# A reordered opening in a two-layer hybrid attention kernel on eight cores

**Profile.** One profiled execution on the slowest core, in us unless ns is written; L12 is line 12 of the kernel. 1 busy time (PEld: TensorE's weight loads), 2 busy tenths in 40 slices (PEclk: granted clock), 3 DMA queues, 4 the chain that ended last, 5 costly groups with the idle time before them and its releaser, 6 DMA issues.

```text
span 1077.3 us, 20857 instructions; the slowest of 8 cores (1070.1 to 1077.4 us)
## 1 busy us (share of the span) xinstructions
...
## 2 busy tenths in 40 slices
...
DMA packets 41298, 74.53 MB, mean 69 GB/s; under 512 B 8880, under 2 KB 17328, under 8 KB 41200
## 3 DMA queue, kind: packets, MB, share of 16 engines
...
## 4 chain that ended last, share of the span: by engine, by line
PE 57%; ACT 13%; DVE 11%; issue 8%; DMA 5%; POOL 4%; SPq 1%; DVEq 0%; POOLq 0%; ACTq 0%
PE pp L794 12%; PE pp L946 10%; PE pp L982 9%; ACT pt L1173 7%; PE pp L860 6%; PE pp L744 4%; PE pp L765 4%; PE pp L703 3%; DMA wo<-w_ada 2%; PE pp L660 2%; ACT junk L1043 2%; PE pp L680 2%; DMA xb<-xs 2%; DVE R L1324 2%; DVE R L1229 1%
## 5 line engine op out<-in xcount | busy, mean ns | idle before, releaser
L1173 ACT ACTIVATE pt<-pp 128x1024 bf16<-128x1024 f32 x448 | 454.7, 1023 | 251.8 <-PE pp L946 233.7
L794 PE MATMUL pp<-xn,wi 128*128 128x512 bf16 x672 | 168.7, 385 | 2.2 <-DVE mixf L1353 1.1
L946 PE MATMUL pp<-qg,kv 64*128 64x512 bf16 x576 | 118.7, 409 | 45.9 <-ACT pt L1173 43.6
L982 PE MATMUL pp<-kv,pt 128*128 128x65 bf16 x2304 | 125.1, 199 | 6.2 <-ACT pt L1173 3.1
L982 PEld LDWEIGHTS pp<-kv,pt 128*128 128x128 bf16 x2304 | 89.9, 100 | 76.9 <-issue 73.3
L1707 POOL TENSOR_TENSOR xb<-R,xb 128x512 f32<-128x512 f32 x60 | 77.3, 1293 | 93.4 <-DVE R L1443 93.2
L946 PEld LDWEIGHTS pp<-qg,kv 64*128 64x128 bf16 x576 | 27.9, 93 | 153.3 <-ACT pt L1173 92.8
L1627 POOL TENSOR_SCALAR ss<-ss 128x8 f32<-128x8 f32 x42 | 10.2, 243 | 227.7 <-DVE ss L1269 227.5
L794 PEld LDWEIGHTS pp<-xn,wi 128*128 128x128 bf16 x672 | 58.9, 99 | 57.9 <-issue 3.0
L1634 POOL TENSOR_TENSOR rs<-ss,half 128x8 f32<-128x8 f32 x42 | 70.8, 1685 | 8.7 <-POOL ss L1627 8.4
L1700 POOL TENSOR_TENSOR mixf<-R 128x512 bf16<-128x512 f32 (+1 forms) x16 | 18.4, 1152 | 158.5 <-DVE R L1406 158.5
...
## 6 DMA issues: line engine op xcount, KB each, us to landing
...
```

Of the source, the lines that this page charges most:

```text
L794: mm = first(e.matmul(banks[b], lhsT=wi[:, k, FEATS[name]:FEATS[name] + 128], rhs=xn_of(t)[:, k, :], start=(k == 0), stop=(k == 7)))
L946: mm = e.matmul(banks[st + ab], lhsT=KT[64 * ab:64 * ab + 64, kt * 128:(kt + 1) * 128], rhs=q[64 * ab:64 * ab + 64, j, :], start=True, sto ...
L982: mm = e.matmul(banks[4 + ab][:, 66 * i:66 * i + 65], lhsT=pt[:, idx % NPT, ab * 512 + i * 128:ab * 512 + (i + 1) * 128], rhs=V[:, vt, ab, ...
L1173: e.activation(out=pt[:, idx % NPT, :], in_=pp[:, st * 512:(st + 2) * 512], func=AF.Exp, scale=0.125)._wait_ge(*at("st", a, idx)).then_inc ...
```

**Old kernel.**

| what | value |
|---|---|
| median of 3 runs | 1081.34 us (1080.52 to 1084.97) |
| the profiled execution's own time | 1079.03 us |
| its span on the page (slowest core) | 1077.3 us |
| cores' spans | 1070.1 to 1077.4 us |
| TensorE busy | 81% |
| ScalarE busy | 59% |
| VectorE busy | 50% |
| GpSimd busy | 33% |
| DMA share, 0 to 45 us | 0.89 |
| TensorE busy, 92 to 120 us | 16.43 of 28.00 us |

**Task.**

```python
def _layer(x, mod, ...):
    shift, scl, gate = jnp.split(mod, 3, axis=-1)
    xn = _rmsnorm(x, norm_g) * (1 + scl) + shift
    proj = xn @ w_in
    q, k, v, z_a, h_c, b_c, c_c, z_c, u_p, z_p = jnp.split(proj, SPLIT_IDX, axis=-1)
    q = _rmsnorm(q.reshape(B, n, N_HEADS, HEAD_DIM), q_g)
    k = _rmsnorm(k.reshape(B, n, N_KV_HEADS, HEAD_DIM), k_g)
    ...
    q = _apply_rope(q, angs)
    k_all = jnp.concatenate([_apply_rope(k, angs), ctx_k], axis=1)
    ...
    attn = _attend(q, k_all, v_all) * jax.nn.silu(z_a)
    conv = b_c * _short_conv(c_c * h_c, conv_w, conv_b) * jax.nn.silu(z_c)
    pool = _pool_mix(u_p, pool_w, pool_scale) * jax.nn.silu(z_p)
    out = jnp.concatenate([attn, conv, pool], axis=-1) @ w_out
    return x + gate * out, k, v
```

**Change tried.** The program's list is reordered. In the opening the second group's `S` moves behind the first group's `N`, the first group's `S` ahead of `WQ`, and `Y` of the first group up; the gate weights are asked for in `WQ` behind the query weights, where they were asked for in `WF`; the rows of the third and fourth group are asked for once the query weights have landed. In the stages behind the opening, units of the same kinds are moved by a few places (not shown). A new kind of unit, `NT`, is allowed for and nowhere used.

```diff
-    (None, [("MA", 0, 0, 0), ("WQ", 0), ("S", K0[0]), ("S", K0[1]), ("MA", 0, 0, 1), ("MA", 0, 1, 0), ("MA", 0, 1, 1), ("MA", 0, 2, 0),
-        ("MA", 0, 2, 1), ("MT", 0, 0), ("MT", 0, 1), ("Y", K0[0]), ("MA", 0, 3, 0), ("XE", K0[0]), ("MA", 0, 3, 1), ("N", K0[0], 0), ("MT", 0, 2),
-        ("MT", 0, 3), ("N", K0[0], 2), ("N", K0[0], 1), ("N", K0[0], 3), ("Y", K0[1]), ("KX", K0[0]), ("N", K0[1], 0), ("N", K0[1], 1),
-        ("KV", K0[0], 0), ("N", K0[1], 2), ("N", K0[1], 3), ("RM", K0[1]), ("RM", K0[0]), ("KV", K0[1], 0), ("WF", 0), ("KX", K0[1]), ("XE", K0[1]),
-        ("KV", K0[1], 1), ("KV", K0[0], 1), ("KC", K0[0]), ("KC", K0[1]), ("KT", K0[0]), ("Q", S0[0], 0), ("KT", K0[1]), ("Q", S0[0], 1),
-        ("RM", S0[0]), ("QC", S0[0], 0), ("QC", S0[0], 1), ("Z", S0[0], 0), ("Z", S0[0], 1), ("RL", K0[3]), ("Z", S0[0], 2), ("Q", S0[0], 2),
-        ("QT", S0[0], 0), ("Z", S0[0], 3), ("QT", S0[0], 1), ("Q", S0[0], 3), ("QC", S0[0], 2), ("QC", S0[0], 3), ("S", K0[2]), ("QT", S0[0], 2),
-        ("S", K0[3]), ("QT", S0[0], 3), ("RL", S0[1]), ("Y", K0[2])]),
+    (None, [("MA", 0, 0, 0), ("S", K0[0]), ("MA", 0, 0, 1), ("MA", 0, 1, 0), ("Y", K0[0]), ("MA", 0, 1, 1), ("WQ", 0), ("MA", 0, 2, 0), ("MT", 0, 0),
+        ("MT", 0, 1), ("MA", 0, 2, 1), ("MA", 0, 3, 0), ("N", K0[0], 0), ("MT", 0, 2), ("MA", 0, 3, 1), ("MT", 0, 3), ("N", K0[0], 1),
+        ("N", K0[0], 2), ("N", K0[0], 3), ("KX", K0[0]), ("S", K0[1]), ("RM", K0[0]), ("Y", K0[1]), ("KV", K0[0], 0), ("KV", K0[0], 1),
+        ("N", K0[1], 0), ("N", K0[1], 1), ("N", K0[1], 2), ("N", K0[1], 3), ("XE", K0[0]), ("KX", K0[1]), ("KC", K0[0]), ("KV", K0[1], 0),
+        ("KV", K0[1], 1), ("Q", S0[0], 0), ("KT", K0[0]), ("RM", K0[1]), ("WF", 0), ("RM", S0[0]), ("Z", S0[0], 0), ("KC", K0[1]), ("Q", S0[0], 1),
+        ("QC", S0[0], 0), ("KT", K0[1]), ("Z", S0[0], 1), ("Q", S0[0], 2), ("QC", S0[0], 1), ("QT", S0[0], 0), ("XE", K0[1]), ("Z", S0[0], 2),
+        ("Q", S0[0], 3), ("QC", S0[0], 2), ("QT", S0[0], 1), ("Z", S0[0], 3), ("QC", S0[0], 3), ("QT", S0[0], 2), ("RL", K0[3]), ("QT", S0[0], 3),
+        ("S", K0[2]), ("S", K0[3]), ("RL", S0[1]), ("RM", K0[3]), ("Y", K0[2])]),
...
@@ -1770,9 +1771,10 @@
                     rope_load(K0[1])
                     weights_in(0, ("Q", QO, KO))
                     rope_load(S0[0])
+                    weights_in(0, ("Z", ZAO, HCO))
                     rope_load(K0[2])
                 elif kind == "WF":
-                    weights_in(0, ("Z", ZAO, HCO), ("F", HCO, IN_W))
+                    weights_in(0, ("F", HCO, IN_W))
                 elif kind == "W2":
                     weights_out(1)
                 elif u == ("MT", 0, 5):
@@ -1853,7 +1855,9 @@
             e.dma_start(out=bcol[:], in_=bcol_d).then_inc(*up("d_bcol"))
             pieces_in(0, 2)
             pieces_in(0, 3)
-            for t in K0[1:4]:
+            group_in(K0[1][2])
+            wait(("d_wiQ", 0))
+            for t in K0[2:4]:
                 group_in(t[2])
             e.dma_start(out=ptab[:], in_=ptab_d).then_inc(*up("d_ptab"))
             wait(("d_wiF", 0))
```

More of the change, by code:

```diff
@@ L271 @@
[L271 to L280, removed]
@@ new lines @@
+    (S0[0], [("N", K0[2], 0), ("N", K0[2], 1), ("XE", K0[2]), ("N", K0[2], 2), ("N", K0[2], 3), ("Y", K0[3]), ("KV", K0[2], 0), ("KV", K0[2], 1),
+        ("N", K0[3], 0), ("RM", K0[2]), ("idle", 4), ("N", K0[3], 1), ("N", K0[3], 2), ("N", K0[3], 3), ("XE", K0[3]), ("KV", K0[3], 0), ("CK", 0),
+        ("XH", S0[0]), ("KC", K0[2]), ("H", S0[0]), ("KT", K0[2]), ("KV", K0[3], 1), ("KC", K0[3]), ("f", S0[0], "zp1"), ("RM", S0[1]),
+        ("f", S0[0], "zp0"), ("f", S0[0], "u1"), ("KT", K0[3]), ("by", 26), ("f", S0[0], "u0"), ("f", S0[0], "h0"), ("f", S0[0], "c0"),
+        ("f", S0[0], "h1"), ("f", S0[0], "c1"), ("PO", S0[0], 1), ("f", S0[0], "zc0"), ("f", S0[0], "b0"), ("PO", S0[0], 0), ("XH", S0[1]),
+        ("f", S0[0], "zc1"), ("idle", 4), ("f", S0[0], "b1"), ("MA", 0, 4, 0), ("Y", S0[1]), ("H", S0[1]), ("idle", 8), ("N", S0[1], 0),
+        ("N", S0[1], 1), ("MA", 0, 4, 1), ("N", S0[1], 2), ("N", S0[1], 3), ("Q", S0[1], 0), ("Z", S0[1], 0), ("QC", S0[1], 0), ("Z", S0[1], 1),
+        ("Q", S0[1], 1), ("Z", S0[1], 2), ("QT", S0[1], 0), ("idle", 8), ("MT", 0, 4), ("idle", 2), ("QC", S0[1], 1), ("Q", S0[1], 2),
+        ("QT", S0[1], 1), ("Q", S0[1], 3), ("Z", S0[1], 3), ("MA", 0, 5, 0), ("QC", S0[1], 2), ("MA", 0, 5, 1), ("f", S0[1], "zp1"),
+        ("f", S0[1], "zp0"), ("QC", S0[1], 3), ("MT", 0, 5), ("QT", S0[1], 2), ("S", P0), ("QT", S0[1], 3), ("f", S0[1], "u1"), ("f", S0[1], "u0"),
@@ L281 @@
         ("f", S0[1], "h0"), ("f", S0[1], "c0"), ("f", S0[1], "h1"), ("f", S0[1], "c1"), ("PO", S0[1], 1), ("f", S0[1], "zc0"), ("f", S0[1], "b0"),
         ("PO", S0[1], 0)]),
[L283 to L287, removed]
-        ("f", P0, "c0"), ("f", P0, "h1"), ("f", P0, "c1"), ("PO", P0, 1), ("f", P0, "zc0"), ("f", P0, "b0"), ("PO", P0, 0), ("f", P0, "zc1"),
[L289 to L301, removed]
-        ("f", S0[3], "h0"), ("MA", 1, 1, 1), ("f", S0[3], "c0"), ("f", S0[3], "h1"), ("f", S0[3], "c1"), ("PO", S0[3], 1), ("f", S0[3], "zc0"),
-        ("MA", 1, 2, 0), ("f", S0[3], "b0"), ("MA", 1, 2, 1), ("MT", 1, 1), ("idle", 2), ("PO", S0[3], 0), ("f", S0[3], "zc1"), ("f", S0[3], "b1"),
-        ("MA", 1, 3, 0), ("MT", 1, 2), ("S", K1[1]), ("MA", 1, 3, 1), ("MT", 1, 3)]),
@@ L305 @@
[L305 to L314, removed]
@@ L315 @@
-    (S1[0], [("AT", S0[3], 3), ("Z", S1[0], 3), ("O", S0[3], 0, 0), ("O", S0[3], 0, 1), ("O", S0[3], 1, 0), ("O", S0[3], 1, 1), ("O", S0[3], 2, 0),
-        ("S", K1[3], 0), ("idle", 2), ("S", K1[3], 1), ("O", S0[3], 2, 1), ("O", S0[3], 3, 0), ("O", S0[3], 3, 1), ("RL", S1[1]), ("S", K1[3], 2),
-        ("idle", 8), ("S", K1[3], 3), ("XE", K1[3]), ("idle", 5), ("Y", K1[3]), ("XH", S1[0]), ("W2",), ("N", K1[3], 0), ("N", K1[3], 1),
-        ("N", K1[3], 2), ("N", K1[3], 3), ("KV", K1[3], 0), ("KV", K1[3], 1), ("f", S1[0], "zp1"), ("idle", 6), ("RM", K1[3]), ("f", S1[0], "zp0"),
-        ("KC", K1[3]), ("f", S1[0], "u1"), ("H", S1[0]), ("KT", K1[3]), ("idle", 2), ("f", S1[0], "u0"), ("f", S1[0], "h0"), ("f", S1[0], "c0"),
-        ("f", S1[0], "h1"), ("RM", S1[1]), ("f", S1[0], "c1"), ("PO", S1[0], 1), ("f", S1[0], "zc0"), ("S", P1), ("f", S1[0], "b0"),
-        ("PO", S1[0], 0), ("f", S1[0], "zc1"), ("f", S1[0], "b1"), ("XH", S1[1]), ("by", 40), ("Q", S1[1], 0), ("Z", S1[1], 0), ("QC", S1[1], 0),
-        ("H", S1[1]), ("Z", S1[1], 1), ("Q", S1[1], 1), ("QT", S1[1], 0), ("Z", S1[1], 2), ("QC", S1[1], 1), ("Q", S1[1], 2), ("QT", S1[1], 1),
-        ("QC", S1[1], 2), ("Q", S1[1], 3), ("QC", S1[1], 3), ("Z", S1[1], 3), ("idle", 8), ("QT", S1[1], 2), ("QT", S1[1], 3), ("Y", P1)]),
@@ L324 @@
-    (S1[1], [("N", P1, 0), ("N", P1, 1), ("N", P1, 2), ("N", P1, 3), ("AT", S1[0], 1), ("idle", 2), ("KV", P1, 0), ("KV", P1, 1), ("Q", P1, 0),
-        ("KC", P1), ("O", S1[0], 0, 0), ("O", S1[0], 0, 1), ("Z", P1, 0), ("Z", P1, 1), ("O", S1[0], 1, 0), ("QC", P1, 0), ("KT", P1),
-        ("O", S1[0], 1, 1), ("F", S1[0], 0), ("O", S1[0], 2, 0), ("F", S1[0], 1), ("Q", P1, 1), ("O", S1[0], 2, 1), ("O", S1[0], 3, 0),
-        ("QT", P1, 0), ("Q", P1, 2), ("QC", P1, 1), ("O", S1[0], 3, 1), ("Z", P1, 2), ("F", S1[0], 2), ("Z", P1, 3), ("QT", P1, 1), ("F", S1[0], 3),
-        ("f", P1, "zp1"), ("QC", P1, 2), ("Q", P1, 3), ("QC", P1, 3), ("f", P1, "zp0"), ("f", P1, "u1"), ("QT", P1, 2), ("f", P1, "u0"),
-        ("QT", P1, 3), ("f", P1, "h0"), ("f", P1, "c0"), ("idle", 4), ("f", P1, "h1"), ("f", P1, "c1"), ("PO", P1, 1), ("f", P1, "zc0"),
-        ("f", P1, "b0"), ("PO", P1, 0), ("f", P1, "zc1"), ("f", P1, "b1"), ("by", 40), ("f", S1[1], "zp1"), ("f", S1[1], "zp0"), ("f", S1[1], "u1"),
-        ("f", S1[1], "u0"), ("by", 51), ("O", P1, 0, 0), ("O", P1, 0, 1), ("O", P1, 1, 0), ("F", P1, 0), ("O", P1, 1, 1), ("O", P1, 2, 0),
-        ("O", P1, 2, 1), ("F", P1, 1), ("O", P1, 3, 0), ("O", P1, 3, 1), ("f", S1[1], "h0"), ("f", S1[1], "c0"), ("f", S1[1], "h1"),
-        ("f", S1[1], "c1"), ("PO", S1[1], 1), ("f", S1[1], "zc0"), ("f", S1[1], "b0"), ("PO", S1[1], 0), ("f", S1[1], "zc1"), ("f", S1[1], "b1"),
-        ("idle", 1), ("OA", S1[1], 0, 0), ("F", P1, 2), ("OA", S1[1], 0, 1), ("OA", S1[1], 1, 0), ("OA", S1[1], 1, 1)]),
@@ L335 @@
-    (None, [("OA", S1[1], 2, 0), ("F", P1, 3), ("OA", S1[1], 2, 1), ("OA", S1[1], 3, 0), ("AT", S1[1], 3), ("O", S1[1], 0, 0), ("O", S1[1], 0, 1),
-        ("O", S1[1], 1, 0), ("O", S1[1], 1, 1), ("O", S1[1], 2, 0), ("O", S1[1], 2, 1), ("O", S1[1], 3, 0), ("O", S1[1], 3, 1), ("F", S1[1], 0),
+    (S0[1], [("f", S0[1], "zc1"), ("f", S0[1], "b1"), ("Y", P0), ("AT", S0[0], 2), ("N", P0, 0), ("N", P0, 1), ("N", P0, 2), ("N", P0, 3),
+        ("Q", P0, 0), ("KV", P0, 0), ("KV", P0, 1), ("KC", P0), ("Z", P0, 0), ("O", S0[0], 0, 0), ("Z", P0, 1), ("QC", P0, 0), ("KT", P0),
+        ("Q", P0, 1), ("O", S0[0], 0, 1), ("O", S0[0], 1, 0), ("Z", P0, 2), ("QT", P0, 0), ("O", S0[0], 1, 1), ("Q", P0, 2), ("QC", P0, 1),
```

(38 more changed lines are left out.)

16 lines of the change are left out of this document (15 added, 1 removed).

**Outcome.** Faster: a run takes 0.71% less time than it did.

The changed kernel took 1076.14 us (median of 20 runs), the kernel before 1085.15 us (median of 20 runs). The ratio is 0.9929, with a 95% interval from 0.9908 to 0.9951: 0.7% faster, about 7.7 us. The medians hold disturbed runs of both kernels as well, the ratio does not. In its profiled execution the eight cores spanned 1053.5 to 1073.7 us, where they had spanned 1070.1 to 1077.4 us.

What follows compares the result with a forecast made beforehand. Before attention nothing runs at its peak: transfers, layer 0's modulation and short hand-overs between engines set the pace. Sum: 1081.3 - 8 (attention sooner) + 1 (later-loaded groups) = about 1074 us, range 1065 to 1083.

Steps and rivals of the forecast that it cites:

- plus or minus 3 us: Behind the opening: the many reordered units change no work, so the forecast took them as plus or minus 3 us.
- attention 8 us sooner: End of the opening: attention, which started at 122.91 us, was expected 8 us sooner.
- Row scales ahead of the weight requests, and ScalarE free of the second group's squares: First normalised group: scales ahead of requests, squares behind; key matmuls at about 60 us for 68.24, 8 us sooner.
- The last modulation copy, put at 52.5 us: Opening, VectorE: copy of the last modulation product, ready near 52.4 us, was to run at 52.5 for 57.89.
- from 45 us on: Opening: GpSimd was said to stand in the weight requests from 45 us, computing the first row scales at 54.01.
- The rows of the second group land at 59 to 62 us: Opening: the second group's rows, landed at 62.4 us before, were allowed 59 to 62; 2 to 5 us won.
- Without two more groups beside them: Opening transfers: the second group's rows, 18.34 us from issue to landing, were to land at 59 to 62 us.
- The reordered queries and keys behind the second group: Late opening: Q projection moves ahead of the key transposes; GpSimd's 6.09 us stall leaves the first keys' chain.
- The rival of the forecast: Opening: gate request stalls GpSimd to near 75 us, attention 3 to 5 us later, 1087 us; slower given 0.10.
- 1 us given back because the later-loaded groups are closer to their use: Behind the opening: 1 us added to the time because groups loaded later are closer to their use.

**Why the prediction was right in the time and wrong in the reason.**

The forecast was 1074 us from 1081.3, so 0.7% faster; the measured change is 0.7% (ratio 0.9929). Its number held by luck: two wrong terms cancelled.

**The main cause is a list the forecast gave no direction.** It took everything behind the opening as plus or minus 3 us. With the opening put back as it was and the new later lists kept, the kernel was still 1.3% faster (0.9874, interval 0.9818 to 0.9931). With the list of one stage alone exchanged, that in which the first second-layer attention group runs, it was 1.0% faster (0.9897, interval 0.9841 to 0.9953): that stage fell from 132.4 to 125.1 us. There the fourth group's norm and keys, the features and the next group's queries run between exponentials, TensorE waited 1 to 3 us at a time for results of VectorE, and a new order hides part of these waits: over the stage 18.7 us of them per core became 12.5, while the waits on ScalarE rose from 2.7 to 4.4. With that list alone exchanged the stage fell by 7.8 us in means over the cores. Of these, 4.6 are idle time of TensorE (21.9 to 17.3 us). The other 3.2 are busy time, and 4.9 us less at the lower clock level (1.2 GHz for 2.4; 18.4 to 13.5 us) go with them. What this is worth can be estimated: on core 2 of the kernel before a 64x512 matmul of line 946 took 386 ns between 859.6 and 875.8 us, at the upper level, and 604 ns behind 879.6, at the lower, so 4.9 us at the lower level are some 1.8 us lost at most. The rest of the 3.2 us was not traced.

On core 2 the kernel before shows two gaps of TensorE in this stage, and the granted clock falls from 1.00 between 849.0 and 855.4 us to 0.54 in the 3.7 us behind it:

```profile
851.08 0.40 PE L818 MATMUL pp<-identb,att 128*128 128x128 bf16 x4 [1.69 <-DVE uph L1350]
...
855.11 1.50 PE L744 MATMUL pp<-wi,kv 128*128 128x512 bf16 x4 [2.08 <-DVE qg L1341]
```

That the clock of TensorE falls back after stretches in which it idles is what the Trainium skill says in "TensorE: Matmul & The Clock Gate", section "HAM oscillation — how this bites in real kernels"; the trace agrees in the order of things, as this spell follows the gaps. That the gaps caused it was not tried by a run of its own, and with the one list exchanged the same core still has two such gaps (1.67 and 1.69 us, before 849.5 and 854.4) and a spell of the same length behind them.

**The step that failed in the opening: "attention 8 us sooner".** It began 2.8 us later (126.2 for 123.4 us, median of the cores; 125.3 in the kernel with the new opening alone, against 122.4 to 123.5 in the five profiled with the old one), and with the new opening alone in the kernel before the time did not move (ratio 1.0018, interval 0.9980 to 1.0056). Point by point:

- Row scales ahead of the weight requests, and ScalarE free of the second group's squares: right as a mechanism. The scales came at 38.1 us for 54.0 on the slowest cores and the first key matmuls at 61.9 for 68.1, 6.2 us earlier where 8 were forecast. The last modulation copy, put at 52.5 us, came at 56.9, since its weights were asked for later. One reading behind this step was wrong without harm to the sum: that GpSimd stands in the weight requests "from 45 us on". The 45.09 in brackets is how long it had been idle, up to 49.16 us, until a modulation product on TensorE released it. In the changed kernel the same request still waited until 48.93, but the scales now stand ahead of it.
- "The rows of the second group land at 59 to 62 us": wrong, and this is what sank the rest. Their squares began at 68.3 for 62.3. The forecast took the request to stay at 44 us. It went out at 49.3. VectorE takes its work in the order of the list, and the scaling of the first group's rows now stood ahead of the copy of the second modulation product. So the copy, ready to run near 29 us, waited for the row scales at 39.2 and for 2.7 us of scaling: it ran at 41.9 for 28.5 (medians). TensorE turned that product into columns before it did the second half of the next one, and the end of that half frees the buffers whose new weights stand ahead of the rows in the queue. With the scaling alone moved back behind those copies the request left at 45.5 us and attention began at 122.0, 4.2 us sooner than in the changed kernel; so 3.8 of the 5.5 us are this step. The rest fits the turning of the first two products, which the new order puts ahead of the half that frees the buffers (3.57 us on one core); that was not tried by itself.
- "Without two more groups beside them" the rows were to land faster: wrong. From request to first square it took 18.5 us before (17.3 to 18.0 in four more kernels with the old requests), 19.1 after, and 18.6 and 19.5 in two more with the new ones: no faster, and perhaps 1 us slower. The two groups held back stand behind these rows in the same queue. In the kernel before the three were asked for within 1.4 us and landed 18.3, 28.0 and 36.7 us after their requests, so one after the other and not together; that the ones behind took nothing from the first is argued from this, as holding them back was not tried without the gate weights. The transfers beside the rows come from GpSimd's queue. The forecast priced what was taken away behind the rows and not the gate weights put beside them, though the DMA engines' share was already 1.00 from 45 to 70 us in the kernel before. The Trainium skill says in "DMA: Bandwidth & Descriptors", section "Issuing engines are not separate DMA queues", that transfers started by different engines run on the same DMA engines and interleave. The traces fit: between 44 and 75 us GpSimd's queue had a share of 28.8% before and 50.3% after, on the slowest core of each.
- The reordered queries and keys behind the second group were forecast to help, and this stretch did get shorter: from the second group's key matmuls to attention it took 47.8 us before (48.9 to 49.4 in four more kernels with the old opening) and 44.9 in all three with the new one, which gives back half or more of the rows' delay. Which of the moved units did it was not tried apart.
- The rival of the forecast, GpSimd held in the gate-weight request until about 75 us, came only in part. On the slowest core GpSimd stood 8.03 us behind the gate request, but was free again at 62.4 us, well ahead of the second group's squares, for which it next waits and which ended near 74.7.
- "1 us given back because the later-loaded groups are closer to their use": not seen. The stage that uses them took 153.6 us with the new opening alone and 152.5 to 154.2 in the four kernels with the old opening and the old lists around it.

So 8 us forecast for the opening were 2.8 us of loss, and plus or minus 3 us forecast behind it were some 13 us of gain (the sum of the stages' medians in the profiled executions, which for the changed kernel was a quick one), and together they came to 0.7% in the time.
